# A two-layer decoder trunk: rows turned in halves, the norm moved into the softmax scale, and each head's scores placed behind the next head's queries

### Which function is being tuned?

```python
proj = rmsnorm(h, mix_norm[l]) @ w_in[l]
...                                    # state-space, latent-attention and sparse-attention mixers
y_ssm = y * sigmoid(y @ w_glu)         # y = gelu(states @ c + d * u)
y = concatenate([rmsnorm(y_ssm, g[:o1]), rmsnorm(y_mla, g[o1:o2]), rmsnorm(y_nsa, g[o2:])])
h = h + y @ w_out[l]
q  = rmsnorm(h, g_x) @ wq              # 4 heads of 256
kv = rmsnorm(mem, g_mem) @ wkv         # keys and values of 256 memory tokens
s  = einsum(q, k) * 256 ** -0.5
o  = einsum(softmax(s), v)
h = h + o @ wo
hn = rmsnorm(h, ffn_norm[l])
h = h + swiglu(hn)                     # layer 0; top-2-of-8 experts in layer 1
```

### Which lines change?

The order of work on TensorE, ScalarE and VectorE is changed in both layers. The gated unit goes ahead of the last head's outputs and of the memory values; its GELU on ScalarE goes into the head loop. The rows of the mixers are scaled half by ScalarE and half by VectorE, and are turned in two halves with half a projection between them. The rows of h are turned as they are, without the scaling by the root of the mean square; that factor goes into the scale of the softmax (xsc), which is computed while the queries run. The first query takes its columns as they come, the scores of a head follow the next head's query, and the first half of the last projection starts after the second of four heads' outputs. Left out of the diff below are a counter value in the expert stage and the unchanged helpers.

```diff
@@ -118,23 +118,26 @@
         _job(f"bu{STATES[_i]}", "dve")
     _job(f"pT{_i}", "act")
 
+_job("yr", "dve")
+_job("gl", "act")
 _job("mv0_0", "act")
 _job("mv0_1", "act", 12)
-_job("yr", "dve")
-_job("gl", "act")
+for _i in range(2):
+    _job(f"yT{_i}", "dve")
 _job("mv1_0", "act")
 _job("mv1_1", "act", 14)
-for _i in range(4):
+for _i in range(2, 4):
     _job(f"yT{_i}", "dve")
 for _i in range(2):
     _job(f"wo{_i}_0", "dve")
     _job(f"wo{_i}_1", "dve", 16 + 2 * _i)
-for _i in range(4):
-    _job(f"xT{_i}", "dve")
-for _i in range(4):
+    for _k in range(2):
+        _job(f"xT{2 * _i + _k}", "dve")
+for _i in range(XH):
     _job(f"xq{_i}", "act", 19 + _i)
-for _i in range(XH):
-    _job(f"xs{_i}", "act")
+    if _i:
+        _job(f"xs{_i - 1}", "act")
+_job(f"xs{XH - 1}", "act")
 _job("xp0", "dve")
 for _i in range(XH):
     if _i + 1 < XH:
...
@@ -302,6 +305,7 @@
         xnm = small[:, 420:428]
         xri = small[:, 428:436]
         ssh = small[:, 436:440]
+        xsc = small[:, 440:442]
 
         banks = [ctx.enter_context(nc.psum_tensor(f"bank{i}", [P, 512], F32)) for i in range(8)]
         ob = [banks[5], banks[6]]
...
@@ -1405,6 +1409,33 @@
                     mm(ob[1][:, hh * 64:(hh + 1) * 64], p[:, 128:256], v[0], start=True, stop=False)
                     mm(ob[1][:, hh * 64:(hh + 1) * 64], p[:, 256:384], v[1], start=False, stop=True).then_inc(pe_note[l], 1)
 
+                def first_query():
+
+                    up, lo = split_chunk(19)
+                    wait_free(pe, l, "xq0")
+
+                    def block(m, k):
+                        w = slice(k * 256 + m * P, k * 256 + (m + 1) * P)
+                        return split_product(pe, bank("xq0")[:, m * T:(m + 1) * T], up[:, w], lo[:, w],
+                                             colr[:, k, :], xor[:, k, :], k == 0, k == KD - 1)
+
+                    wait_drained(pe, l, "wo1_0")
+                    turn_blocks("x", h, (2, 3), 0)
+                    wait_drained(pe, l, "xT1")
+                    block(0, 0)
+                    block(0, 1)
+                    wait_drained(pe, l, "wo1_1")
+                    turn_blocks("x", h, (2, 3), 1)
+                    block(0, 2)
+                    block(0, 3)
+                    for k in range(4, KD):
+                        if k % 2 == 0:
+                            wait_drained(pe, l, f"xT{k // 2}")
+                        block(0, k)
+                    for k in range(KD):
+                        ins = block(1, k)
+                    finish("xq0", ins)
+
                 for i in range(LEAD):
                     scores(i)
                 pe.wait_ge(mem_split[l], KD)
@@ -1424,9 +1455,6 @@
                         outputs(i - 1)
                     if i in STATES_OUT:
                         state_outputs(STATES_OUT[i])
-                outputs(HEADS - 1)
-
-                tokens_out("mv0", MEM_VALUES, colr, memr)
 
                 pe.wait_ge(ys_ready[l], 1)
                 wait_free(pe, l, "yr")
@@ -1440,20 +1468,24 @@
                         ins = mm(bank("gl")[:, t * T:(t + 1) * T], uT[:, k, t * P:(t + 1) * P], glu[:, k, :],
                                  start=(k == 0), stop=(k == 1))
                 finish("gl", ins)
-                tokens_out("mv1", MEM_VALUES + 2, colr, memr)
-
+                outputs(HEADS - 1)
+                tokens_out("mv0", MEM_VALUES, colr, memr)
+                tokens_out("mv1", MEM_VALUES + 2, colr, memr, (0,))
                 pe.wait_ge(row_ready[l], 4)
-                transpose_rows("y")
+                transpose_rows("y", row, (0, 1))
+                tokens_out("mv1", MEM_VALUES + 2, colr, memr, (1,))
+                transpose_rows("y", row, (2, 3))
+                wait_drained(pe, l, "yT1")
+                tokens_out("wo0", 15, colr, xor, (0,))
                 wait_drained(pe, l, "yT3")
-                tokens_out("wo0", 15, colr, xor)
-                tokens_out("wo1", 17, colr, xor)
-
-
-                pe.wait_ge(row_ready[l], 6)
-                transpose_rows("x")
-                for i in range(XH):
-                    features_out(f"xq{i}", 19 + i, colr, xor, "x" if i == 0 else None)
-                for i in range(XH):
+                tokens_out("wo0", 15, colr, xor, (1,))
+                tokens_out("wo1", 17, colr, xor, (0,))
+                wait_drained(pe, l, "wo0_1")
+                transpose_rows("x", h, (0, 1))
+                tokens_out("wo1", 17, colr, xor, (1,))
+                first_query()
+
+                def memory_scores(i):
                     wait_drained(pe, l, f"xq{i}")
                     wait_free(pe, l, f"xs{i}")
                     for t in range(TT):
@@ -1461,6 +1493,12 @@
                             ins = mm(bank(f"xs{i}")[:, t * T:(t + 1) * T], xq[:, 2 * i + m, t * P:(t + 1) * P], xk[:, 2 * i + m, :],
                                      start=(m == 0), stop=(m == 1))
                     finish(f"xs{i}", ins)
+
+                for i in range(1, XH):
+                    features_out(f"xq{i}", 19 + i, colr, xor)
+                    if i:
+                        memory_scores(i - 1)
+                memory_scores(XH - 1)
                 def turn_probabilities(i):
                     pe.wait_ge(xprob_ready[l], i + 1)
                     wait_free(pe, l, f"xp{i}")
@@ -1482,8 +1520,10 @@
                             ins = mm(bank(f"xo{i}")[:, m * T:(m + 1) * T], xv[:, kt, a:a + P], pt[:, i % 2, kt * T:(kt + 1) * T],
                                      start=(kt == 0), stop=(kt == 1))
                     finish(f"xo{i}", ins)
+                wait_drained(pe, l, "xo1")
+                tokens_out("xw0", 23, xor, colr, (0,))
                 wait_drained(pe, l, "xo3")
-                tokens_out("xw0", 23, xor, colr)
+                tokens_out("xw0", 23, xor, colr, (1,))
                 tokens_out("xw1", 25, xor, colr, (0,))
                 wait_drained(pe, l, "xw0_1")
                 transpose_rows("f", h, (0, 1))
@@ -1644,6 +1684,9 @@
                         m = MEMK[i]
                         exponentials(i + LEAD)
                         layer_chunk_upper(act, l, MEM_FIRST + m + 1)
+                        if m == XH - 1:
+                            act.wait_ge(ys_pre[l], 2)
+                            A(uT[:, :, :], uT[:, :, :], ACT.Gelu_apprx_tanh).then_inc(ys_ready[l], 1)
                         wait_tile(act, l, f"mk{m}")
                         drained(A(xk[:, 2 * m:2 * m + 2, :], bank(f"mk{m}")[:, :], ACT.Copy))
                     wait_tile(act, l, f"pT{i}")
@@ -1654,43 +1697,49 @@
                         exponentials(i + LEAD)
                 layer_chunk_upper(act, l, MEM_VALUES + 1)
 
-                def memory_values(m):
-                    for t in range(TT):
-                        wait_tile(act, l, f"mv{m}_{t}")
-                        drained(A(xv[:, t, m * 512:(m + 1) * 512], bank(f"mv{m}_{t}")[:, :], ACT.Copy))
-
-                act.wait_ge(ys_pre[l], 2)
-                A(uT[:, :, :], uT[:, :, :], ACT.Gelu_apprx_tanh).then_inc(ys_ready[l], 1)
-                layer_chunk_upper(act, l, MEM_VALUES + 2)
-                memory_values(0)
+                def memory_values(m, t):
+                    wait_tile(act, l, f"mv{m}_{t}")
+                    drained(A(xv[:, t, m * 512:(m + 1) * 512], bank(f"mv{m}_{t}")[:, :], ACT.Copy))
+
                 wait_tile(act, l, "gl")
                 drained(A(pt[:, 0, :], bank("gl")[:, :], ACT.Tanh, scale=0.5))
+                layer_chunk_upper(act, l, MEM_VALUES + 2)
+                memory_values(0, 0)
+                act.wait_ge(rstd_ready[l], 3)
+                for s, (a, n) in enumerate(((0, 256), (256, 384), (640, 384))):
+                    ins = A(row[:, 0, a:a + n], row[:, 0, a:a + n], ACT.Copy, scale=rstd[:, 2 * s:2 * s + 1])
+                ins.then_inc(row_ready[l], 1)
+                memory_values(0, 1)
                 layer_chunk_upper(act, l, MEM_VALUES + 3)
-                act.wait_ge(rstd_ready[l], 3)
-                for t in range(TT):
-                    for s, (a, n) in enumerate(((0, 256), (256, 384), (640, 384))):
-                        ins = A(row[:, t, a:a + n], row[:, t, a:a + n], ACT.Copy, scale=rstd[:, 2 * s + t:2 * s + t + 1])
-                    ins.then_inc(row_ready[l], 1)
                 layer_chunk_upper(act, l, 15)
-                memory_values(1)
-                transposes_upper(l, "y", C_OUT)
-                for c in range(16, 21):
+                transposes_upper(l, "y", C_OUT, (0, 1))
+                memory_values(1, 0)
+                layer_chunk_upper(act, l, 16)
+                transposes_upper(l, "y", C_OUT, (2, 3))
+                memory_values(1, 1)
+                for c in range(17, 19):
                     layer_chunk_upper(act, l, c)
-                scale_rows(4)
-                transposes_upper(l, "x", C_XN)
+                transposes_upper(l, "x", C_XN, (0, 1))
+                layer_chunk_upper(act, l, 19)
```

(101 more changed lines are left out.)

### What does the profiler show before the change?

One profiled execution on the slowest core, in us unless ns is written; L12 is line 12 of the kernel. 1 busy time (PEld: TensorE's weight loads), 2 busy tenths in 40 slices (PEclk: granted clock), 3 DMA queues, 4 the chain that ended last, 5 costly groups with the idle time before them and its releaser, 6 DMA issues.

```text
span 1796.3 us, 24345 instructions
## 1 busy us (share of the span) xinstructions
PE 1683.4 (94%) x8492; PEld 1406.2 (78%) x8492; DVE 1363.4 (76%) x1523; ACT 1084.5 (60%) x1196; POOL 207.0 (12%) x234
## 2 busy tenths in 40 slices
PE   6899899999988998978999999999999999999995
PEld 5778787888786886867888888888888888888784
DVE  5876556554477755466998898988989989889895
ACT  4355443444444545326777777777777777777773
POOL 1833000100056310012000000000000000000200
PEclk8999999999999998989999999999999999999998
DMA  9402342955531124238999999999999999999992
GB/s 358 158 24 71 120 162 94 384 190 187 187 129 59 48 94 141 94 106 341 373 372 382 375 378 373 380 381 385 375 387 373 381 377 370 379 375 360 412 374 89
DMA packets 68697, 475.94 MB, mean 265 GB/s; under 512 B 7543, under 2 KB 9079, under 8 KB 13976
## 3 DMA queue, kind: packets, MB, share of 16 engines
q1 hardware_dynamic: 63816, 453.01, 66.0%
q0 software_dynamic: 4816, 22.08, 3.1%
HBM read 461.82 MB, written 13.24 MB: 264 GB/s over the span
## 4 chain that ended last, share of the span: by engine, by line
PE 82%; DVE 8%; ACT 3%; POOL 3%; issue 2%; DMA 2%; DVEq 0%; POOLq 0%; ACTq 0%; SPq 0%
PE bank L427 23%; PE bank L429 23%; PE bank L428 23%; POOL big L2196 1%; ACT upper L470 1%; PE bank L619 1%; DVE lower L451 1%; DMA skewed_bias<-big 1%; PE bank L1391 1%; DVE xel L960 1%; PE bank L1461 1%; POOL small L2196 1%; PE bank L1178 1%; PE bank L1482 1%; PE bank L1281 1%
## 5 line engine op out<-in xcount | busy, mean ns | idle before, releaser
L476 DVE TENSOR_TENSOR lower<-ring,upper 128x2048 fp32r<-128x2048 f32 x369 | 845.6, 2292 | 144.7 <-ACT upper L470 132.0
L470 ACT ACTIVATE upper<-ring 128x2048 fp32r<-128x2048 f32 x369 | 706.2, 1915 | 108.7 <-PE bank L429 102.5
L427 PE MATMUL bank<-upper,xeu 128*128 128x512 f32 x896 | 361.1, 403 | 6.7 <-DVE xel L960 3.4
L429 PE MATMUL bank<-upper,xel 128*128 128x512 f32 x896 | 351.6, 392 | 0.0
L428 PE MATMUL bank<-lower,xeu 128*128 128x512 f32 x896 | 350.8, 391 | 0.0
L427 PE MATMUL bank<-upper,htu 128*128 128x512 f32 x536 | 209.7, 391 | 4.9 <-DVE htl L974 3.4
L429 PE MATMUL bank<-upper,htl 128*128 128x512 f32 x536 | 208.8, 390 | 0.0
L428 PE MATMUL bank<-lower,htu 128*128 128x512 f32 x536 | 208.8, 389 | 0.0
L427 PEld LDWEIGHTS bank<-upper,xeu 128*128 128x128 f32 x896 | 169.0, 189 | 39.1 <-DVE lower L476 4.2
L429 PEld LDWEIGHTS bank<-upper,xel 128*128 128x128 f32 x896 | 168.9, 189 | 36.1
L428 PEld LDWEIGHTS bank<-lower,xeu 128*128 128x128 f32 x896 | 169.5, 189 | 31.9
(11 more groups left out here) (379 smaller groups left out, 2566.0 us busy)
## 6 DMA issues: line engine op xcount, KB each, us to landing
ring<-in_weights SPq DMA_DIRECT2D x423, 1024.0 KB, 5.2
routed_rows<-g POOLq DMA_DIRECT2D x1, 4096.0 KB, 36.7
lp<-in_lparams POOLq DMA_DIRECT2D x1, 3634.5 KB, 14.3
lp<-in_lparams SPq DMA_DIRECT2D x1, 3584.0 KB, 29.6
memraw<-routed_rows POOLq DMA_DIRECT2D x7, 512.0 KB, 6.3
expert_rows<-xk POOLq DMA_DIRECT2D x7, 512.0 KB, 6.7
skewed_bias<-big SPq DMA_DIRECT2D x1, 1152.0 KB, 19.5
row<-in_mem SPq DMA_DIRECT2D x1, 1024.0 KB, 5.0
```

What stands on the lines that cost most here:

```text
L427: pe.matmul(to, x_up, w_up, start=start, stop=False, skip_group_check=True)
L429: return pe.matmul(to, x_lo, w_up, start=False, stop=stop, skip_group_check=True)
L470: act.activation(upper[:, third(q), :], ring[:, q % RING, :], ACT.Copy).then_inc(done, 1)
L476: dve.tensor_tensor(lower[:, q % RING, :], ring[:, q % RING, :], f32(upper[:, third(q), :]), ALU.subtract).then_inc(done, 1)
```

### How long did it take before?

| | |
|---|---|
| median of three runs | 1799.3 us |
| the profiled execution's own time | 1798.2 us |
| its span | 1796.3 us |
| mean granted TensorE clock | 0.972 |
| TensorE matmul busy | 1683.4 us (94%) |
| VectorE busy | 1363.4 us (76%) |
| ScalarE busy | 1084.5 us (60%) |
| GpSimd busy | 207.0 us (12%) |
| chain that ended last, TensorE's share | 82% |
| first memory value product, layer 0 | 177.77 us |
| first product of the last attention projection, layer 0 | 285.83 us |

### What was expected?

Each layer around the change is bound by TensorE, waiting on VectorE, ScalarE and GpSimd. 10.7 us idle plus 3.5 us slow clock makes 14, less 1 for the GELU: 13 a layer, 26 in both, so 1773 us (1766 to 1783).

### What happened to the run time?

Change in run time: -1.5%.

The kernel after takes 1771.7 us (median of four runs, 1768.37 to 1775.61), against 1799.3 us before (1797.79 to 1801.87): a ratio of 0.9851, 95% interval 0.9832 to 0.9871. The profiled execution has a span of 1766.5 us, and TensorE's busy time falls only from 1683.4 to 1674.3 us. The gain is mostly idle time and slow clock.

The account below looks back on a forecast made before the run.

Parts of the forecast that it names:

- the 1.7 us wait at the split of a memory-value chunk: TensorE's idle time at a memory-value chunk's split in each layer; forecast to go nearly whole.
- the 3.95 us wait ahead of the output projection: TensorE's idle time before the output projection in each layer; forecast to go nearly whole.
- half a projection behind each turning: At the turnings of rows: half a projection put behind each one, with no product removed.
- the 3.98 us wait: Between output projection and queries: forecast to shrink to 1 us, with squares, root and scaling no longer between.
- the 2.4 us of waits: Ahead of the products with the probabilities: 2.44 us to shrink to 1.8; last maximum and two divisions stay ahead.
- the 1.4 us wait ahead of it: TensorE's idle time ahead of the last projection in each layer; forecast to go.
- 4.8 us a layer at stake: Slow clock after waits in three stretches, 1.6 + 1.7 + 1.5 us; 3.5 us of it forecast as won.
- 9.7 us forecast net of the GELU: Waits won in each layer: 10.7 us of idle time, with 1 us taken off for the GELU.
- 1 us for the GELU and its table load: Cost taken off each layer's gain because the GELU and its table load now sit among the heads.
- The feared slowdown: Strict chunk order makes TensorE wait 1.5 us more at ten chunks: about 1805 us; chance of slower 0.02.
- the expert phase keep its length: Expert phase: forecast to keep its length and only start earlier.

### Why was the prediction nearly right, and where its steps were off?

The prediction was 1773 us, 26 us less than before; the kernel took 1771.7 us, 27.6 us less. The main cause of the gain: between the last state output of the attention heads and the first product of the last attention projection (the section), TensorE waited 13.4 us in layer 0 and 13.9 us in layer 1 for rows and chunks to be normalised, turned, split and drained, and ran slowly behind some of those waits (granted clock 0.50 in 210 to 212 us); after the change it waits 4.9 us in each and keeps the full clock. The section went from 120.2 and 120.0 us to 106.2 us in both layers, 27.8 us together. That the sum came out within 1.6 us is partly luck: the waits that went were forecast too large and the slow clock too small. Undoing one part at a time says what each is worth in a layer.

- **The mixers' rows.** The prediction had the 1.7 us wait at the split of a memory-value chunk and the 3.95 us wait ahead of the output projection go nearly whole. They did: 0.5 us is left. It named one cause, half a projection behind each turning, and counted the GELU's new place among the heads only as a cost. That step fell short: the gain needs two edits, the halves and the gated unit ahead of the memory values. With the rows turned whole but the gated unit early, a layer lost 5.6 us; with the rows in halves but the gated unit late, it lost 5.5 us, as TensorE then waited 4.4 us for the scaled rows. Before, with neither, the last product of the output projection started 67.35 and 68.17 us behind the last state output in the two layers; with both edits, and the rows of h still scaled and turned whole, it started 61.49 and 61.48 us behind it. So the two together are worth 5.9 and 6.7 us, and either alone brings 0.2 to 0.4 us in layer 0 and 1.0 to 1.2 us in layer 1. Layer 1 before ran slowly for longer there (0.50 in 686 to 690 us and 0.70 in 690 to 692 us, against 0.50 in 210 to 212 us and 0.66 in 212 to 214 us in layer 0), which is part of its larger figure. The scaling shared by ScalarE and VectorE stayed in both of these runs; what it is worth alone isn't known.
- **The rows of h.** The prediction had the 3.98 us wait shrink to 1 us; 0.27 + 0.92 us is left. With h scaled and turned whole again, a layer lost 5.0 and 4.0 us; with h unscaled but turned whole, only 0.8 and 0.9 us. So it is the norm in the softmax scale that pays here, 3.7 us in the mean, and the halves bring 0.8 us. The factor's own chain still runs, but beside the queries:

```profile
233.94 0.08 DVE L1802 DVE_READ_ACCUMULATOR2_ANT small<- 128x1 f32 x1
234.06 0.16 DVE L1799 TENSOR_TENSOR small<-small 128x2 f32<-128x2 f32 x1
234.25 0.17 DVE L1805 TENSOR_SCALAR small<-small 128x2 f32<-128x2 f32 x1
234.33 2.29 DVE L455 TENSOR_TENSOR lower<-ring,upper 128x2048 fp32r<-128x2048 f32 x1
234.50 2.67 POOL L2254 TENSOR_TENSOR small<-small,cst 128x2 f32<-128x2 f32 x1 [41.10 <-DVE small L1805]
```

- **Scores behind the next query.** The prediction had the 2.4 us of waits shrink to 1.8 us; they are 1.43 + 0.64 = 2.1 us. The last head's maximum, exponential and divisions still stand between the scores and the outputs, and the split of a chunk of the last projection (chunk 24) lies on the path as well. In the chain that ended last of the kernel after, ScalarE's softmax and its split of the chunk, VectorE's half of the split and two drains come between the scores and the last outputs (start, length, what):

```profile
258.05 3.47 PE bank L1493 x16
261.55 0.70 DVE small L2152
...
262.93 0.74 ACT attn L1731 x3
263.67 1.81 ACT upper L451
...
265.50 1.01 DVE lower L455
266.51 1.20 issue
267.71 0.68 DVE colr L2187
268.39 0.61 DVE pt L2168
...
269.05 3.72 PE bank L1520 x16
```

  With the scores back behind all queries a layer lost 2.3 and 1.5 us.
- **The last projection.** The prediction had the 1.4 us wait ahead of it go; it went, and holding the projection back again cost 1.7 and 1.8 us a layer.
- **The slow clock, the term that was sized too small.** The prediction counted 4.8 us a layer at stake, from three slow stretches, and 3.5 us won. All of it was won: the granted clock is 1.00 in every stretch of the section after. TensorE's busy time in the section, for the same products, fell from 106.75 to 101.35 us in layer 0 and from 106.06 to 101.30 us in layer 1, so the clock gave back 5.4 and 4.8 us, where 3.5 us was forecast. Layer 1 had only two of the three slow stretches: around the first products with the probabilities its granted clock was 1.00 before (749 to 766 us), where layer 0 had 0.89 (275 to 289 us). The waits that went are 8.5 and 9.0 us, against 9.7 us forecast net of the GELU. These two errors nearly cancel. The Trainium skill's TensorE: Matmul & The Clock Gate, Part 1, has a busy engine granted 2.4 GHz and an idle one dropped to 1.2 GHz. By that rule the loss is taken back by closing the waits rather than by removing work, and the trace agrees: the granted clock rose from 0.87 to 1.00 in 228 to 241 us with no product removed.
- **The GELU, right in size and wrong in cause.** The prediction took off 1 us for the GELU and its table load in the head loop; the wait is 1.17 us, and it is gone when the gated unit and its GELU are put back behind the memory values. But the table load was over at 172.89 us, and ScalarE then stood 1.84 us until VectorE had made the GELU's input, which came behind a chunk's split. TensorE waited for the head's drain behind it:

```profile
171.63 2.29 DVE L455 TENSOR_TENSOR lower<-ring,upper 128x2048 fp32r<-128x2048 f32 x1 [2.86 <-ACT upper L451]
173.84 0.87 DVE L2087 SCALAR_TENSOR_TENSOR uT<-uT,lp,bank 128x256 f32<-128x256 f32 x2
...
171.61 1.28 ACT L1689 ACT_TABLE_LOAD   x1
174.74 0.63 ACT L1689 ACTIVATE uT<-uT 128x512 f32<-128x512 f32 x1 [1.84 <-DVE uT L2087]
```

  The Trainium skill's ScalarE: Activation LUTs, section What ACT_TABLE_LOAD costs, puts the load at about 1283 ns, and the 1.28 us here agree.
- **The feared slowdown** was a wait at each chunk's split, 1.5 us at ten chunks. Two such waits are left in the section, 0.47 and 0.27 us.

The worths of the parts nearly add up: 5.9 (mixers' rows and gated unit) + 5.0 (rows of h) + 2.3 (scores) + 1.7 (last projection) = 14.9 us in layer 0, where 14.0 us were measured, and 6.7 + 4.0 + 1.5 + 1.8 = 14.0 us in layer 1, where 13.8 us were. The prediction also let the expert phase keep its length. From the first product of the last attention projection in layer 1 to the end, the profiled executions took 1034.3 us before, 1031.4 us after and 1031.7 to 1034.9 us with one part undone, so the difference is scatter. That the GELU's wait would go if its input were made ahead of the split wasn't tried.

### What carries over to other kernels?

Where a matmul stream waits for a chain on other engines, look for a factor that can go into a later per-row scale: taking squares, root and scaling off the path was worth 3.7 us a layer here, over four times what the halves brought at the same place. Halves hide a turning only if their input is ready that early; check both ends, since either edit alone brought at most 0.4 of 5.9 us in one layer and 1.2 of 6.7 us in the other. And price a wait of TensorE with the slow clock behind it: 8.5 and 9.0 us of waits took 5.4 and 4.8 us of slow clock with them.

### What did the runs show of the hardware?

- **When the clock fell.** In the section, waits of 3.95 and 3.98 us were followed by a lower granted clock each time (0.93 and 0.87 before), and so were 4.4 us with the gated unit late (0.79) and 3.98 us with h scaled (0.81, 0.91). The wait of 1.70 us by itself, at a chunk's split before, was not (1.00 in 189 to 205 us). The pair of 1.7 and 0.7 us, with about 1.4 us of turning between them, came out both ways. With the scores behind the queries, it was followed by 0.90 in layer 0, but the same place in layer 1 had 1.00, with the same busy time, 12.56 of 15 us. The kernel before did the same, slow in layer 0 (first line) and at full clock in layer 1 (second line; the granted clock is the third number from the end):

```profile
274.50:279.00 4.50, 4.43 (x15) 3.56 (x16) 3.75 (x7) 2.20 (x2) 0.00 (x0) 0.62 0.00 0
...
749.00:766.00 17.00, 13.63 (x65) 10.95 (x66) 9.96 (x21) 5.21 (x9) 0.00 (x0) 1.00 0.00 1
```

  Undoing one and the same part cost 0.8 us (scores behind the queries) to 1.1 us (h scaled) more in one layer than in the other of the same execution. In the kernel after, no wait of the section is over 1.43 us, and the clock stays at 1.00.
- **GpSimd beside a split.** The root of two values a row took 0.70 us before, when VectorE had nothing to do, and 2.67 us after, when it began 0.17 us behind a 2.29 us split on VectorE and ended at 237.17 us, 0.55 us behind the split's end. The line before is:

```profile
235.39 0.70 POOL L2196 TENSOR_TENSOR small<-small,cst 128x2 f32<-128x2 f32 x1 [35.98 <-DVE small L1756]
```

  The Trainium skill's SBUF — State Buffer, section SBUF: two separate sides, calls the port pair that VectorE and GpSimd share an exclusive lock, which a VectorE operation with two SBUF inputs takes too against a GpSimd one that reads SBUF; the 2.67 us agree, though no run here tells a lock from another cause. It costs TensorE nothing here: it has no wait between 232.69 and 262 us. The mixers' root, of six values a row, took 3.3 us beside such a split in both kernels, and there it stands ahead of the scaled rows.
